# Two-layer streaming encoder, one core: half of layer 1's own modulation products go from TensorE to VectorE

## The chip, the cores and the metric

The kernel runs on one core of a Trainium2 chip. The time is device microseconds of one execution, taken as the median over several runs. The profile is one further execution, recorded with a time for every instruction.

## The reference

Two layers of an encoder work on 288 tokens of width 1024 at once: 256 of a first chunk and 32 of a later one. Cut to what matters here:

```python
def trunk_layer(x, c, params, past, conv_prefix):
    mod = jax.nn.silu(c) @ w_mod + b_mod            # (1024,) @ (1024, 6 * 1024), one c for each of the two groups
    shift1, scale1, gate1, shift2, scale2, gate2 = [m[:, None, :] for m in jnp.split(mod, 6, axis=-1)]
    h = rms_norm(x, g1) * (1 + scale1) + shift1
    y, rows = token_mixers(h, w_in, ..., w_out, past)   # input projection, four mixers, gates, output projection
    x = x + gate1 * y
    h = rms_norm(x, g2) * (1 + scale2) + shift2
    f, conv_state = conv_ffn(h, w_up, w_conv, b_conv, w_down, conv_prefix)
    return x + gate2 * f, ...
```

All is float32. `rope` turns queries and keys of two mixers by position: each row is multiplied by a cosine, its partner row by a sine, and both are added.

## The kernel before

**Layout.** Features lie on partitions, tokens on the free axis: eight tiles of 128 features by 288 tokens. Every weight matrix comes as pieces of 128x1024 (512 KB) through a ring of four slots `raw`. ScalarE rounds a piece to its high part `whi`, GpSimd takes `wlo` = `raw` - `whi` (line 596), and TensorE makes three matmuls for each 128x128 block: high by high, high by low, low by high. A high part is made when the piece four before it is done on TensorE.

**Order.** Each engine has its own program, written out by hand; they meet in semaphores. Each layer has these stages: the input projection, the mixers and the gates (tiles `t`, in the order of `TILES`), the output projection, the up projection with its convolution, and the down projection ("down stage", eight tiles `m` of three pieces each).

**Modulation.** `w_mod` of one layer is twelve blocks of 512 columns. A block is two *pairs*; a pair is 1 MB in `mraw`, four row tiles of 128x512. TensorE multiplies each with 32 columns of `cpad`, which holds silu(c), in float32: `mod_quad` (lines 648 to 655), four matmuls of 32x512 that write to the four quarters of bank 5 (`MOD_BANK`) and add up there. The two columns of `cpad` that aren't zero pick the rows of the block. Layer 0's first four blocks are computed ahead of all. Layer `l`'s other eight ("own") blocks follow as pairs 0 to 15 behind the tiles 8, 10, ... 38, and in layer 0 the first four blocks of layer 1 as pairs 16 to 23. SyncE loads a pair when the one before has been read.

**Rotation.** `swap(n)` is a matmul on TensorE with a permutation, which puts the partner rows in a bank; `rotate(n)` on VectorE (lines 1806 to 1818) multiplies and adds and raises `roped`. Swaps 0, 1, 2 stand behind tile 4 and use banks 4, 3, 5. Behind tile 6 TensorE has the matmul of line 1065, which spreads the rotated key and waits for `roped` 1. On VectorE the loop over the first six tiles scales each tile when TensorE is done with it; `rotate(0)` stands in that loop behind tile 4 (position 3), `rotate(1)` behind the loop, so behind the scaling of tile 6, and `rotate(2)` with tile 7. Line 1077 on TensorE waits for small weights that VectorE writes after `rotate(2)`.

**Down stage.** TensorE (lines 1205 to 1216) takes tile `m` into bank `m % 2`. For each tile VectorE (lines 2219 to 2225) runs `add_back` (line 1782), then in layer 0 `u_low`: a copy, the wait for ScalarE's square, the addition of squares (line 1668), and `ol`, the low part of the next layer's scaled input (line 1802). ScalarE makes square and `oh` (lines 1289, 1295). Layer 1 begins on TensorE with `first_tile`: four blocks, the sum of squares over partitions (line 668), four blocks. SyncE loads the raw pieces in twos (lines 530 to 535), each two when the low part of the piece three before is ready.

Of the kernel before, what the change touches and what calls it, by code (L numbers as in the profile page):

```python
# [20 lines left out]
F32 = mybir.dt.float32  # L21
F32R = mybir.dt.float32r
ALU = mybir.AluOpType
# [30 lines left out]
SWAP_AT = {4: (0, 1, 2), 22: (3,), 24: (4,), 26: (5,), 28: (6,)}  # L54
SWAP_BANK = (4, 3, 5, 4, 4, 4, 4)
# [12 lines left out]
MOD_BLOCKS = NMOD // 4  # L68
Q_IN, Q_GATE, Q_BRANCH, Q_OUT, Q_UP = 0, 26, 58, 66, 74
# [133 lines left out]
def encoder(nc, x_fm, mod_first, mod_vecs, c_fm, stream, vecs, consts, final_g, keys_t, vals, kidx_t, logf_past, w_sp_t,  # L203
            y_fm, o_proj, o_ki, o_vb, o_logf, o_conv):
    with ExitStack() as ctx:
# [41 lines left out]
        hup, _, n3 = place("hup", [P, KT, CC], F32, at=proj_at + n + n2)  # L247
# [27 lines left out]
        conv, _, _ = place("conv", [P, 4, CC], F32, at=kv_at)  # L275

# [16 lines left out]
        shifts, _, _ = place("shifts", [P, NI, 2], F32)  # L293
        ctx.enter_context(nc.sbuf_tensor("fence", [P, top[0] - base + 64], mybir.dt.uint8))
# [122 lines left out]
        y_ready = sem("y_ready")  # L417
        fin = [sem(f"final{i}") for i in range(6)]
# [28 lines left out]
        def mod_pairs(l):  # L447

            return MOD_PAIRS if l + 1 < DEPTH else MOD_B_PAIRS
# [33 lines left out]
        def _(sp):  # L483
# [12 lines left out]
            for l in range(DEPTH):  # L496
# [31 lines left out]
                def out_rounds():  # L528

                    with sp.Fori(0, (NSTEP - S_OUT) // 4) as r:  # L530
                        for q in (S_OUT, S_OUT + 2):
                            sp.wait_ge(lo_ready, upto(l, lo_ready, r * 4 + (q - 2)))
                            for j in range(2):
                                slot = slot_for(l, q + j)
                                sp.dma_start(raw[:, slot, :], rounds[l, r * 2 + (NMOD + q + 1) // 2, j]).then_inc(raw_loaded[slot], 16)

                def load_mod(n):

                    sp.wait_ge(mod_read, upto(l, mod_read, n))
                    sp.dma_start(mraw[:], rounds[l, NIN // 2 + n].rearrange("s p n -> p s n")).then_inc(mod_loaded, 32)  # L540
# [37 lines left out]
                out_rounds()  # L578
# [61 lines left out]
        def _(pe):  # L640
# [7 lines left out]
            def mod_quad(bank, j, half, pieces):  # L648

                for g in range(4):  # L650
                    at = 32 * (4 * half + g)
                    i = mm(ps[32 * g:32 * g + 32, bank, :], cpad[:, at + 30 - 2 * j:at + 62 - 2 * j],  # L652
                           pieces[g // 2][:, (g % 2) * 512:(g % 2 + 1) * 512], start=(j + half == 0), stop=True,
                           skip_group_check=True)
                i.then_inc(mod_read, 1)
# [32 lines left out]
            for l in range(DEPTH):  # L688
                def mod_pair(n):

                    pe.wait_ge(mod_loaded, upto(l, mod_loaded, 32 * (n + 1)))
                    m = n - MOD_B_PAIRS
                    if m == 0:
                        pe.wait_ge(mod_ready, upto(l, mod_ready, 1))
                    k = n if m < 0 else m
                    mod_quad(MOD_BANK, k // 2, k % 2, [mraw[:, i, :] for i in range(2)])
# [66 lines left out]
                def swap(n):  # L763
# [5 lines left out]
                    pe.wait_ge(bank_free[i % 2], taken(l, i // 2 + 1))  # L769
                    if n == 3:  # L770
# [261 lines left out]
                for q, tile in enumerate(TILES):  # L1032
# [99 lines left out]
                    for n in range(mod_pairs(l)):  # L1132
                        if mod_step(n) == t:
                            mod_pair(n)
# [505 lines left out]
        def _(dve):  # L1640
            V = nc.vector
            V.memset(cpad[:], 0.0).then_inc(c_ready, 1)

# [81 lines left out]
            for l in range(DEPTH):  # L1725
# [270 lines left out]
                for tile in TILES:  # L1996
# [131 lines left out]
                    if t == mod_step(MOD_B_PAIRS - 1) + 1:  # L2128
                        mod_take(MOD_BANK, upto(l, mod_read, MOD_B_PAIRS))
# [251 lines left out]
```

## Time and profile before

| | us |
|---|---|
| median of 3 runs | 1114.75 |
| lowest, highest | 1114.19, 1116.99 |
| span of the profiled execution | 1111.5 |
| its own total time | not listed |
| TensorE busy | 1086.6 (98%) |
| GpSimd busy | 699.3 (63%) |
| ScalarE busy | 596.6 (54%) |
| VectorE busy | 554.5 (50%) |

The span goes from the first to the last instruction; the time of a run also has what lies around it, so it is a few microseconds longer. The engines run at the same time, so their busy times don't add up. A matmul's end in the profile is modelled, and matmuls overlap: the distance from one start to the next says what one takes.

### The profile page before, as it was taken

The page shows a single profiled execution, that of the slowest core. Times are in us where ns is not written, and L with a number is a line of the kernel's source. Part 1 is how long each engine was busy: PE and PEld are TensorE (multiplying, and loading weights), DVE is VectorE, ACT ScalarE, POOL GpSimd, SP SyncE. Part 2 cuts the span into 40 slices and gives each one's busy share as a digit, 9 for nine tenths or more (in the row PEclk, how much of TensorE's full clock was granted, in tenths as well). Part 3 has the DMA queues.
Part 4 walks back from the last instruction along what each step waited for, and adds up shares of the span by engine and source line. Part 5 has one row for each costly group of instructions (what it writes and reads, how often), then busy time and mean ns, then how long its engine had stood idle before and what let it go on. Part 6 is the DMA issues. An engine that isn't in the chain of part 4 may idle for free.

```text
span 1111.5 us, 23055 instructions
## 1 busy us (share of the span) xinstructions
PE 1086.6 (98%) x8290; PEld 991.6 (89%) x8290; DVE 554.5 (50%) x1337; ACT 596.6 (54%) x1114; POOL 699.3 (63%) x319
## 2 busy tenths in 40 slices
PE   5999999999999999999999999999999999999996
PEld 2887888788899999999998788888999999999996
DVE  4557433455266755553247662454626775555212
ACT  3564545445447766565456544445554676565542
POOL 0874544445567887778877445444657788777882
PEclk9999999999999999999999999999999999999999
DMA  9955646756654355445566555574634435444541
GB/s 358 355 209 223 231 160 232 264 195 226 225 189 153 129 184 180 152 155 185 186 209 244 217 205 186 209 244 164 208 124 136 172 121 189 164 174 152 189 163 74
DMA packets 85695, 214.97 MB, mean 193 GB/s; under 512 B 13336, under 2 KB 33376, under 8 KB 85360
## 3 DMA queue, kind: packets, MB, share of 16 engines
q1 hardware_dynamic: 85616, 213.88, 54.1%
q8 instruction: 54, 0.88, 0.3%
q14 instruction: 25, 0.20, 0.1%
HBM read 208.80 MB, written 5.05 MB: 192 GB/s over the span
## 4 chain that ended last, share of the span: by engine, by line
PE 72%; issue 11%; POOL 8%; DVE 4%; DMA 2%; ACT 2%; SPq 1%; POOLq 0%; DVEq 0%; ACTq 0%
PE ps L720 11%; PE ps L716 11%; PE ps L717 11%; PE ps L755 8%; PE ps L756 7%; POOL wlo L596 7%; PE ps L757 7%; PE ps L652 2%; PE ps L708 2%; PE ps L707 2%; PE ps L706 2%; PE ps L1172 2%; DMA raw<-stream 1%; DVE hup L1737 1%; DMA first<-mod_first 1%
## 5 line engine op out<-in xcount | busy, mean ns | idle before, releaser
L596 POOL TENSOR_TENSOR wlo<-raw,whi 128x1024 fp32r<-128x1024 f32 x282 | 675.0, 2398 | 361.2 <-ACT whi L1266 303.3
L1266 ACT ACTIVATE whi<-raw 128x1024 fp32r<-128x1024 f32 x202 | 211.4, 1053 | 86.1 <-PE ps L720 62.6
L755 PE MATMUL ps<-hh,whi 128*128 128x288 f32 x816 | 249.3, 306 | 0.8 <-ACT gb L1348 0.6
L756 PE MATMUL ps<-hl,whi 128*128 128x288 f32 x816 | 241.8, 296 | 0.0
L757 PE MATMUL ps<-hh,wlo 128*128 128x288 f32 x816 | 241.3, 296 | 0.0
L755 PEld LDWEIGHTS ps<-hh,whi 128*128 128x128 f32 x816 | 153.7, 188 | 38.6 <-issue 35.5
L717 PE MATMUL ps<-ol,whi 128*128 128x290 f32 x576 | 156.9, 297 | 0.0
L716 PE MATMUL ps<-oh,whi 128*128 128x290 f32 x576 | 156.7, 297 | 0.0
L756 PEld LDWEIGHTS ps<-hl,whi 128*128 128x128 f32 x816 | 153.9, 189 | 0.0
L757 PEld LDWEIGHTS ps<-hh,wlo 128*128 128x128 f32 x816 | 153.7, 188 | 0.0
L716 PEld LDWEIGHTS ps<-oh,whi 128*128 128x128 f32 x576 | 108.9, 189 | 0.0
L717 PEld LDWEIGHTS ps<-ol,whi 128*128 128x128 f32 x576 | 108.7, 189 | 0.0
L1573 ACT ACTIVATE conv<-ps,vec 128x290 f32<-128x290 f32 x88 | 52.2, 594 | 96.2 <-DVE ps L2172 96.2
L1348 ACT ACTIVATE gb<-ps,vec 128x288 f32<-128x288 f32 x64 | 32.1, 502 | 131.8 <-PE ps L757 131.8
L716 PE MATMUL ps<-fah,whi 128*128 128x290 f32 x352 | 95.9, 297 | 0.0
L717 PE MATMUL ps<-fal,whi 128*128 128x290 f32 x352 | 95.8, 297 | 0.0
L720 PE MATMUL ps<-oh,wlo 128*128 128x290 f32 x576 | 90.0, 299 | 0.0
L2174 DVE SCALAR_TENSOR_TENSOR conv<-ps,vec,conv 128x290 f32<-128x290 f32 x88 | 45.7, 519 | 80.0 <-ACT tail L1577 80.0
L1273 ACT ACTIVATE whi<-raw 128x1024 fp32r<-128x1024 f32 x80 | 84.7, 1059 | 0.0
L720 PEld LDWEIGHTS ps<-oh,wlo 128*128 128x128 f32 x576 | 82.2, 189 | 0.0
L716 PEld LDWEIGHTS ps<-fah,whi 128*128 128x128 f32 x352 | 66.6, 189 | 0.0
L717 PEld LDWEIGHTS ps<-fal,whi 128*128 128x128 f32 x352 | 66.6, 189 | 0.0
(289 smaller groups left out, 1914.6 us busy)
## 6 DMA issues: line engine op xcount, KB each, us to landing
raw<-stream SPq DMA_DIRECT2D x228, 512.0 KB, 4.3
mraw<-stream SPq DMA_DIRECT2D x40, 1024.0 KB
raw<-stream SPq DMA_DIRECT2D x88, 128.0 KB, 4.8
raw<-stream SPq DMA_DIRECT2D x24, 384.0 KB, 5.4
first<-mod_first SPq DMA_DIRECT2D x16, 512.0 KB, 11.5
raw<-stream SPq DMA_DIRECT2D x28, 256.0 KB, 5.0
o_proj<-proj SPq DMA_DIRECT2D x12, 288.0 KB
kvk<-keys_t SPq DMA_DIRECT2D x6, 512.0 KB, 3.8
```

Source lines behind the costliest of these rows:

```text
L596: nc.gpsimd.tensor_tensor(wlo[:, slot, :], raw[:, slot, :], whi[:, slot, :].bitcast(F32), ALU.subtract).then_inc(lo_ready, 1)
L716: mm(out, whi[:, slot, i * P:(i + 1) * P], high, start=(i == 0 and first), stop=False)
L717: mm(out, whi[:, slot, i * P:(i + 1) * P], low, start=False, stop=False)
L720: last = mm(out, wlo[:, slot, i * P:(i + 1) * P], high, start=False, stop=(i == len(terms) - 1 and final))
L755: mm(out, whi[:, slot, w], high, start=(i == 0), stop=False)
L756: mm(out, whi[:, slot, w], low, start=False, stop=False)
L757: last = mm(out, wlo[:, slot, w], high, start=False, stop=(i == len(terms) - 1))
L1266: A(whi[:, slot, :], raw[:, slot, :], ACT.Copy).then_inc(hi_ready, 1)
L1273: A(whi[:, slot, :], raw[:, slot, :], ACT.Copy).then_inc(hi_ready, 1)
L1348: A(gb[:, g % GB, :], ps[:, t % 2, 0:T], ACT.Sigmoid if g in DIRECT else ACT.Identity, bias=vec[:, v:v + 1]).then_inc(bank_free[t % 2], 1)
L1573: A(conv[:, u, :], ps[:, bank, 2:2 + CC], ACT.Identity, scale=vec[:, at(V_CONV + 2 * 2 * FT + g * FT)], bias=vec[:, at(V_CB + g * FT)])
L2174: conv_link(V.scalar_tensor_tensor(conv[:, u, :], up[:, 1:1 + CC], w[1], conv[:, u, :], ALU.mult, ALU.add))
```

## The change

Blocks 4 to 7 of layer 1's eight own blocks (pairs 8 to 15) are computed in layer 0's down stage, two pairs to a block, 1 MB each as before, called side pairs 0 to 7. VectorE multiplies each row tile with the value of silu(c) on its partition and adds over the eight row tiles, for both groups of tokens, in banks 2 and 3; the last addition writes to `side_sums`. TensorE then adds over the partitions with a column of ones. It does this for two blocks at a time, ahead of down tile 4 of layer 0 and behind tile 8 of layer 1. As bank 5 now holds sums from layer 0's down stage on, swap 2 goes to bank 3, stands behind tile 6 in both layers, and waits for `roped` 2, since swap 1 uses bank 3 too. SyncE's loads of the down stage are written out, with the loads of the side pairs between them; a side pair has `mraw` or the place of `conv`, which is free when `fal` is complete.

```diff
-SWAP_AT = {4: (0, 1, 2), 22: (3,), 24: (4,), 26: (5,), 28: (6,)}
-SWAP_BANK = (4, 3, 5, 4, 4, 4, 4)
+SWAP_AT = {4: (0, 1), 6: (2,), 22: (3,), 24: (4,), 26: (5,), 28: (6,)}
+SWAP_BANK = (4, 3, 3, 4, 4, 4, 4)
...
+SIDE_BLOCKS = 4
+SIDE_LOADS = {8: (1,), 10: (2,), 12: (3,), 16: (4,), 18: (5,), 20: (6,), 22: (7,)}
...
-            return MOD_PAIRS if l + 1 < DEPTH else MOD_B_PAIRS
+            return MOD_PAIRS if l + 1 < DEPTH else own_pairs(l)
+
+        def own_pairs(l):
+
+            return MOD_B_PAIRS - (2 * SIDE_BLOCKS if l else 0)
+
+        def side_pair(i):
+
+            return side_w if i % 2 else mraw
...
+                def load_side(i):
+
+                    if i >= 2:
+                        sp.wait_ge(side_turn, 4 * (i - 1))
+                    n = MOD_B_PAIRS - 2 * SIDE_BLOCKS + i
+                    sp.dma_start(side_pair(i)[:], rounds[1, NIN // 2 + n].rearrange("s p n -> p s n")).then_inc(side_loaded[i % 2], 16)
+
+                def down_pairs():
+
+                    for q in range(S_DOWN, NSTEP, 2):
+                        sp.wait_ge(lo_ready, upto(l, lo_ready, q - 2))
+                        for j in range(2):
+                            slot = slot_for(l, q + j)
+                            sp.dma_start(raw[:, slot, :], rounds[l, (NMOD + q + 1) // 2, j]).then_inc(raw_loaded[slot], 16)
+                        if q - S_DOWN == 8:
+                            sp.wait_ge(fal_ready, upto(l, fal_ready))
+                        for i in SIDE_LOADS.get(q - S_DOWN, ()):
+                            load_side(i)
...
-                out_rounds()
+                if l:
+                    out_rounds(NSTEP)
+                else:
+                    sp.wait_ge(mod_read, upto(l, mod_read))
+                    load_side(0)
+                    out_rounds(S_DOWN)
+                    down_pairs()
...
+                def add_side_blocks(b):
+
+                    pe.wait_ge(side_turn, 8 * (b + 2))
+                    for g in range(4):
+                        row = 2 * (MOD_B_PAIRS // 2 - SIDE_BLOCKS + b + g // 2) + g % 2
+                        i = mm(ps[32 * g:32 * g + 32, MOD_BANK, :], one_pad[:, 31 - row:63 - row], side_sums[:, g // 2, g % 2, :],
+                               start=(b == 0), stop=True, skip_group_check=True)
+                    i.then_inc(side_added, 1)
...
+                    if n == 2:
+                        pe.wait_ge(roped, upto(l, roped, 2))
                     if n == 3:
                         pe.wait_ge(v_tok, upto(l, v_tok, 1))
...
+                            if l and n == 0:
+                                add_side_blocks(2)
                             mod_pair(n)
...
+                    if l == 0 and m == 4:
+                        add_side_blocks(0)
                     for c in range(3):
...
+            V.memset(one_pad[:, 0:31], 0.0)
+            V.memset(one_pad[:, 32:63], 0.0)
+            V.memset(one_pad[:, 31:32], 1.0)
...
+                def add_side_pair(i):
+
+                    dve.wait_ge(side_loaded[i % 2], 16 * (i // 2 + 1))
+                    if i == 4:
+                        dve.wait_ge(side_added, 1)
+                    for c in range(4):
+                        k = 4 * (i % 2) + c
+                        w = side_pair(i)[:, c // 2, c % 2 * 512:(c % 2 + 1) * 512]
+                        if k:
+                            dve.wait_ge(side_turn, 8 * (i // 2) + k)
+                        for g in range(2):
+                            total = ps[:, 2 + g, :]
+                            by = cpad[:, 32 * k + 30 + g:32 * k + 31 + g]
+                            if k == 0:
+                                s = V.tensor_scalar(total, w, by, None, ALU.mult)
+                            else:
+                                s = V.scalar_tensor_tensor(side_sums[:, i // 2 % 2, g, :] if k == KT - 1 else total, w, by, total,
+                                                           ALU.mult, ALU.add)
+                        s.then_inc(side_turn, 1)
+
+                if l + 1 < DEPTH:
+                    add_side_pair(0)
                 for m in range(KT):
                     dve.wait_ge(piece_done, upto(l, piece_done, done(S_DOWN + 3 * m + 2)))
                     add_back(m, DOWN_TILE + m, 40, (0, TP + 2))
                     if l + 1 < DEPTH:
                         u_low(1, m, DOWN_TILE + m)
+                        if m + 1 < 2 * SIDE_BLOCKS:
+                            add_side_pair(m + 1)
```

The engines' rows below give line, operation, operands and shape; a semaphore in brackets is what the row waits for. Line numbers of the changed kernel are its own.

First TensorE in layer 1, from the end of tile 6 to the start of tile 7, before:

```order
L706 MATMUL ps<-oh,whi 128x290
L707 MATMUL ps<-ol,whi 128x290
L708 MATMUL ps<-oh,wlo 128x290
L1065 MATMUL ps<-proj,cst 128x288 [waits roped]
L755 MATMUL ps<-hh,whi 128x288 [waits hl_ready,lo_ready,bank_free0]
```

and the same place of the changed kernel:

```order
L758 MATMUL ps<-oh,whi 128x290
L759 MATMUL ps<-ol,whi 128x290
L760 MATMUL ps<-oh,wlo 128x290
L833 MATMUL ps<-proj,cst 128x288 [waits roped,bank_free1]
L1119 MATMUL ps<-proj,cst 128x288 [waits roped]
L807 MATMUL ps<-hh,whi 128x288 [waits hl_ready,lo_ready,bank_free0]
```

The swap (L833) has come in ahead of the key's matmul (L1065, now L1119), with a wait for `roped` of its own.

Next VectorE in layer 0's down stage, from one add-back to the next, before:

```order
L1782 SCALAR_TENSOR_TENSOR x<-ps,mod,x 128x256 [waits piece_done]
L1782 SCALAR_TENSOR_TENSOR x<-ps,mod,x 128x32
L1791 COPY ps<-x 128x288 [waits ul_ready,bank_free1]
L1668 TENSOR_TENSOR ps<-ps,work 128x288 [waits squares_added,squared,dve_own]
L1802 SCALAR_TENSOR_TENSOR ol<-ps,norm_a,oh 128x256 [waits uh_ready]
L1802 SCALAR_TENSOR_TENSOR ol<-ps,norm_a,oh 128x32
L1782 SCALAR_TENSOR_TENSOR x<-ps,mod,x 128x256 [waits piece_done]
```

and in the changed kernel, where the last rows of tile 2 and the side pair behind them are:

```order
L1863 SCALAR_TENSOR_TENSOR ol<-ps,norm_a,oh 128x256 [waits uh_ready]
L1863 SCALAR_TENSOR_TENSOR ol<-ps,norm_a,oh 128x32
L2296 SCALAR_TENSOR_TENSOR ps<-side_w,cpad,ps 128x512 [waits side_turn,side_loaded1]
L2296 SCALAR_TENSOR_TENSOR ps<-side_w,cpad,ps 128x512
L2296 SCALAR_TENSOR_TENSOR ps<-side_w,cpad,ps 128x512 [waits side_turn]
L2296 SCALAR_TENSOR_TENSOR ps<-side_w,cpad,ps 128x512
L2296 SCALAR_TENSOR_TENSOR ps<-side_w,cpad,ps 128x512 [waits side_turn]
L2296 SCALAR_TENSOR_TENSOR ps<-side_w,cpad,ps 128x512
L2296 SCALAR_TENSOR_TENSOR side_sums<-side_w,cpad,ps 128x512 [waits side_turn]
L2296 SCALAR_TENSOR_TENSOR side_sums<-side_w,cpad,ps 128x512
L1843 SCALAR_TENSOR_TENSOR x<-ps,mod,x 128x256 [waits piece_done]
```

Eight operations of 128x512, in four links of two, have come between `ol` of one tile and the add-back of the next.

Last TensorE in layer 0's down stage of the changed kernel, between down tiles 3 and 4; before, the matmuls of the two tiles follow each other:

```order
L769 MATMUL ps<-fal,whi 128x290
L772 MATMUL ps<-fah,wlo 128x290 [waits lo_ready]
L772 MATMUL ps<-fah,wlo 128x290 x6
L746 MATMUL ps<-side_sums,one_pad 32x512 [waits side_turn,bank_free0]
L746 MATMUL ps<-side_sums,one_pad 32x512 x3
L768 MATMUL ps<-fah,whi 128x290 [waits hi_ready]
```

The group of four with its wait for `side_turn` (16, so side pairs 0 to 3) stands ahead of tile 4.

## Rows read from the trace of the kernel before

**Rows 1.** The page: busy time, and GB/s in 40 equal slices

```profile
PE 1086.6 (98%) x8290; PEld 991.6 (89%) x8290; DVE 554.5 (50%) x1337; ACT 596.6 (54%) x1114; POOL 699.3 (63%) x319
...
GB/s 358 355 209 223 231 160 232 264 195 226 225 189 153 129 184 180 152 155 185 186 209 244 217 205 186 209 244 164 208 124 136 172 121 189 164 174 152 189 163 74
```

**Rows 2.** Waits of TensorE, whole span: us in total, times, longest

```profile
PE ps L652 <- DMA first<-mod_first: 11.3, 3, 10.4
...
PE ps L1077 <- DVE small L2012: 0.2, 1, 0.2
```

**Rows 3.** Chain of waits, 690 to 900 us: start, us, what

```profile
734.53 1.00 PE ps L652 x8
735.53 0.33 PE ps L755
```

**Rows 4.** Chain of waits, 584 to 640 us

```profile
585.83 1.17 PE ps L779 x4
```

**Rows 5.** Timeline of TensorE, layer 0, end of tile 6: start, us

```profile
55.10 0.75 PE L1065 MATMUL ps<-proj,cst 32*128 32x288 f32 x2
```

**Rows 6.** Timeline of VectorE, the same place

```profile
55.21 0.22 DVE L1773 TENSOR_SCALAR shifts<-ps,cst 128x2 f32<-128x2 f32 x1 [1.40 <-PE ps L708]
...
56.62 0.46 DVE L1818 TENSOR_TENSOR proj<-ps,scr 128x288 f32<-128x288 f32 x1
```

**Rows 7.** Timeline of TensorE, layer 1, end of tile 6

```profile
593.39 0.75 PE L1065 MATMUL ps<-proj,cst 32*128 32x288 f32 x2
```

**Rows 8.** Timeline of VectorE, the same place

```profile
594.43 2.15 DVE L1817 TENSOR_TENSOR scr<-proj,cst 128x288 f32<-128x288 f32 x1
596.61 0.46 DVE L1818 TENSOR_TENSOR proj<-ps,scr 128x288 f32<-128x288 f32 x1
```

**Rows 9.** Timeline of GpSimd, the same place

```profile
593.87 4.95 POOL L596 TENSOR_TENSOR wlo<-raw,whi 128x1024 fp32r<-128x1024 f32 x2
```

**Rows 10.** Timeline of VectorE, layer 0's down stage

```profile
516.33 0.63 DVE L1802 SCALAR_TENSOR_TENSOR ol<-ps,norm_a,oh 128x256 fp32r<-128x256 f32 x2
...
527.13 0.64 DVE L1782 SCALAR_TENSOR_TENSOR x<-ps,mod,x 128x256 f32<-128x256 f32 x2 [2.88 <-PE ps L720]
...
531.92 0.47 DVE L1668 TENSOR_TENSOR ps<-ps,work 128x288 f32<-128x288 f32 x1 [3.65 <-ACT work L1289]
532.48 0.65 DVE L1802 SCALAR_TENSOR_TENSOR ol<-ps,norm_a,oh 128x256 fp32r<-128x256 f32 x2
536.00 0.64 DVE L1782 SCALAR_TENSOR_TENSOR x<-ps,mod,x 128x256 f32<-128x256 f32 x2 [2.88 <-PE ps L720]
...
571.47 0.64 DVE L1782 SCALAR_TENSOR_TENSOR x<-ps,mod,x 128x256 f32<-128x256 f32 x2 [2.88 <-PE ps L720]
```

**Rows 11.** Timeline of ScalarE, the same stage

```profile
531.40 0.43 ACT L1289 ACTIVATE work<-x 128x288 f32<-128x288 f32 x1
531.74 0.71 ACT L1295 ACTIVATE oh<-x,norm_a 128x256 fp32r<-128x256 f32 x2
```

**Rows 12.** Groups of VectorE by line and form: busy us, mean ns

```profile
L1882 DVE SCALAR_TENSOR_TENSOR d_keep<-ps,d_keep 128x512 f32<-128x512 f32 x8 | 5.5, 684 | 13.3 <-ACT d_keep L1369 13.3
```

**Rows 13.** Timeline of VectorE, start of layer 1

```profile
575.04 0.47 DVE L1655 SCALAR_TENSOR_TENSOR ps<-ps,rstd 128x288 f32<-128x288 f32 x1 [1.17 <-ACT rstd L1301]
575.54 0.47 DVE L1656 SCALAR_TENSOR_TENSOR ps<-ps,rstd 128x288 f32<-128x288 f32 x1
...
579.38 0.82 DVE L1749 TENSOR_TENSOR ps<-x,ps 128x288 f32<-128x288 f32 x2
```

**Rows 14.** Timeline of TensorE, end of down tile 3

```profile
535.80 0.30 PE L716 MATMUL ps<-fah,whi 128*128 128x290 f32 x1
```

**Rows 15.** Waits, 500 to 575 us

```profile
PEld ps L668 <- DVE work L1668: 0.4, 1, 0.4
```

**Rows 16.** SyncE from 512 us; DMA rate, 516 to 524 us, 40 slices

```profile
511.83 0.85 SPq L535 DMA_DIRECT2D raw<-stream  x2
...
GB/s 21 0 0 0 0 0 0 164 82 205 287 328 430 266 369 328 369 430 451 410 348 430 266 143 20 0 0 0 0 0 0 0 0 0 0 246 287 328 410 348
```

More of the change, by code:

```diff
@@ L246, in encoder @@
         fal, _, n2 = place("fal", [P, FT, CC], F32R, at=proj_at + n)
-        hup, _, n3 = place("hup", [P, KT, CC], F32, at=proj_at + n + n2)
+        hup, hup_at, n3 = place("hup", [P, KT, CC], F32, at=proj_at + n + n2)
         assert n + n2 + n3 <= gates_at + gates_n - proj_at and n + n2 >= proj_n
@@ L275, in encoder @@
         conv, _, _ = place("conv", [P, 4, CC], F32, at=kv_at)
+        side_sums, _, n = place("side_sums", [P, 2, 2, 512], F32, at=hup_at)
+        assert n <= n3
+        side_w, _, _ = place("side_w", [P, 2, PIECE], F32, at=kv_at)
         lf, _, _ = place("lf", [8, T], F32)
@@ L293, in encoder @@
         shifts, _, _ = place("shifts", [P, NI, 2], F32)
+        one_pad, _, _ = place("one_pad", [P, 63], F32)
         ctx.enter_context(nc.sbuf_tensor("fence", [P, top[0] - base + 64], mybir.dt.uint8))
@@ L417, in encoder @@
         y_ready = sem("y_ready")
+        side_loaded = [sem(f"side_loaded{s}") for s in range(2)]
+        side_turn, side_added = sem("side_turn"), sem("side_added")
         fin = [sem(f"final{i}") for i in range(6)]
@@ L526, in _, with out_rounds @@
                 sp.dma_start(lfp[:], logf_past[l]).then_inc(vecs_loaded, 16)
-                def out_rounds():
-                    with sp.Fori(0, (NSTEP - S_OUT) // 4) as r:
+                def load_side(i):
[13 more added lines that the diff above has]
+                            load_side(i)
+                def out_rounds(last):
+                    with sp.Fori(0, (last - S_OUT) // 4) as r:
                         for q in (S_OUT, S_OUT + 2):
@@ L539, in load_mod @@
                     sp.wait_ge(mod_read, upto(l, mod_read, n))
+                    if l and n == 0:
+                        sp.wait_ge(side_turn, 8 * SIDE_BLOCKS)
                     sp.dma_start(mraw[:], rounds[l, NIN // 2 + n].rearrange("s p n -> p s n")).then_inc(mod_loaded, 32)
@@ L646, in turn, with mod_quad @@
                 return mm(out, in_, ident[0:k, 0:k], start=True, stop=True, is_transpose=True)
-            def mod_quad(bank, j, half, pieces):
+            def mod_quad(bank, j, half, pieces, first=True):
                 for g in range(4):
@@ L652, in mod_quad @@
                     i = mm(ps[32 * g:32 * g + 32, bank, :], cpad[:, at + 30 - 2 * j:at + 62 - 2 * j],
-                           pieces[g // 2][:, (g % 2) * 512:(g % 2 + 1) * 512], start=(j + half == 0), stop=True,
+                           pieces[g // 2][:, (g % 2) * 512:(g % 2 + 1) * 512], start=(first and j + half == 0), stop=True,
                            skip_group_check=True)
@@ L695, in mod_pair @@
                     k = n if m < 0 else m
-                    mod_quad(MOD_BANK, k // 2, k % 2, [mraw[:, i, :] for i in range(2)])
+                    mod_quad(MOD_BANK, k // 2, k % 2, [mraw[:, i, :] for i in range(2)], l == 0)
+                def add_side_blocks(b):
[5 more added lines that the diff above has]
+                    i.then_inc(side_added, 1)
                 def product(out, slot, wcols, terms, ready=None, before=0):
@@ L1133, in _ @@
                         if mod_step(n) == t:
+                            if l and n == 0:
+                                add_side_blocks(2)
                             mod_pair(n)
@@ L2128, in _ @@
                     if t == mod_step(MOD_B_PAIRS - 1) + 1:
-                        mod_take(MOD_BANK, upto(l, mod_read, MOD_B_PAIRS))
+                        mod_take(MOD_BANK, upto(l, mod_read, own_pairs(l)))
                     if t == mod_step(MOD_B_PAIRS - 1) + 2:
```

## Prediction

> **What bounds the kernel now.** I read the page's busy table first, then the waits of TensorE, then the chain of waits and the timelines around the places that the diff touches. TensorE is busy 98% of the span [rows 1]. Its waits are nearly all in the start (11.3 us for the first modulation weights); the wait at line 1077 in layer 1 is 0.2 us [rows 2]. So TensorE sets the time everywhere between: a matmul group taken from it is worth what lies between its start and the next start, and any new wait on it costs its full length. The question for each other engine is only whether it can be late for TensorE.
>
> **What is removed and added on TensorE.** Layer 1's pairs 8 to 15 are gone. A pair (four fp32 matmuls of 32x512) takes 1.00 us up to the next tile, and the tile's first matmul then 0.33 instead of the usual 0.14 us [rows 3]. In the chain of waits seven of the eight stand behind other short work, where that 0.2 us stays; one (rows 3) stands alone. Removed: 8 x 1.00 + 0.2 = 8.2 us. Added: two groups of the same form over the sums, one alone in the down stage (1.2 us) and one beside pair 0 of layer 1 (1.0 us): 2.2 us. Net 6.0 us to gain. At the wait for the small weights (line 1077) another 0.2 us goes, since TensorE will come there later than now, as follows.
>
> **The third swap, in both layers.** It moves from behind tile 4 to behind tile 6 and waits for `roped` 2, the second rotation. That rotation can't start before tile 6 is done, because VectorE scales that tile first. So TensorE now stands still from the end of tile 6 until scaling and rotation are over; behind it in its queue wait the key's spreading matmul, tile 7 and all the rest. Nothing covers this.
> - Layer 0: TensorE goes on at 55.10 today [rows 5]; VectorE scales from 55.21 and ends the rotation at 56.62 + 0.46 = 57.08 [rows 6]. All moves forward alike by the swap taken out of tile 4's end (1.17 us for two [rows 4], 0.58 each) and gets it back with the swap. Wait: 57.08 - 55.10 + 0.06 = 2.0 us.
> - Layer 1: TensorE goes on at 593.39 [rows 7], so at 592.81 without the swap. VectorE's product from two SBUF tensors began at 594.43 and took 2.15 us, against about 0.45 in layer 0, and ended just after GpSimd's `wlo` operation that began at 593.87 and lasts 2.4 us [rows 8, 9]. Moved forward by 0.58 us it begins at 593.85. If it gets in ahead of `wlo`, the rotation ends near 594.8: a wait of 2.0 us. If it comes after, it ends as now at 597.07: 597.07 + 0.06 - 592.81 = 4.3 us. A difference of 0.02 us decides, which I can't foretell; both ends are equally near, so I take the middle, 3.1 us, and keep both for the range. (The Trainium skill, SBUF - State Buffer, "SBUF: two separate sides", says that VectorE with two SBUF inputs and GpSimd lock a shared port pair for a whole instruction, whoever is first; the 2.15 us agrees.)
>
> **VectorE's products in the down stage.** One of the eight side pairs is eight operations of 128x512, in four links of two. VectorE's scalar_tensor_tensor of 128x512 takes 0.684 us [rows 12]. Two free operations start 0.09 us closer than one lasts (0.82 for two, where one of that size lasts 0.46), and a link to the next costs 0.03 (0.47 long, 0.50 apart) [rows 6, 13]. A link: 0.60 + 0.684 + 0.03 = 1.31; a side pair D = 4 x 1.31 = 5.25 us. The new ones have at most one tensor in SBUF besides PSUM, as the add-back `x<-ps,mod,x`, which lasts 0.64 us in every tile [rows 10] whatever GpSimd does. Bounds: 8 x 0.60 = 4.8 and 8 x 0.69 + 4 x 0.07 = 5.8 us. By the rule of the Trainium skill (VectorE: DVE Perf Modes, "The DRAIN you can't avoid") the next operation does not start until the pipe is empty, so eight times the whole 0.684 and 5.6 us per side pair; by that the sum below would be 1.4 us higher, at 1121.6. The pairs of operations in rows 13 start sooner than that, and I go by them.
>
> A down tile lasts 8.87 us (527.13 to 536.00) and VectorE works about 2.6 us of it, but it can't use the rest freely: in each tile it waits until ScalarE has squared at 531.40, adds at 531.92 and ends `ol` at 532.48 + 0.65 = 533.13, only then comes the side pair, and the next add-back is due at 536.00 [rows 10, 11].
>
> *Wait at tile 4.* TensorE takes the first group behind tile 3, at 535.80 [rows 14], and waits for side pairs 0 to 3; pair 3 stands behind tile 2's work. At best it runs from 533.13 to 538.4: a wait of 2.6 us. But pair 1 needs its own load. SyncE issues it behind the two loads at 511.83 [rows 16], and the queues fall idle at 516.2, after the first 0.2 us slice of rows 16. One more megabyte at some 350 GB/s (the best slices of the page [rows 1]) takes 3.0 us: it lands at about 519.2, while VectorE is ready at 516.33 + 0.63 = 517.0 [rows 10] and add-back 1 is due at 527.13 - 8.87 = 518.26. From there the chain is VectorE's and ScalarE's alone: D; add-back 0.65; square and `oh` 1.1 [rows 11]; `ol` 0.65; D; the same 2.4 again with 0.1 for the semaphores; D. That is 519.2 + 3 x 5.25 + 4.95 = 539.9, and a wait of 539.95 - 535.80 = 4.1 us. The bounds are 2.6 (landing early) and 5.4 us (landing 1.3 later). Late next are add-back and square of tiles 1 and 2, which hold nothing: bank and high part have three pieces of lead.
>
> *Wait between the layers.* Pair 7 stands ahead of add-back 7. In step again, it starts four tiles behind 533.13, at 568.6, ends at 573.9, and add-back 7, begun at 571.47 now [rows 10], is 2.4 us late. Behind it are the last square, the sum of squares and TensorE's matmul over it, which already waits 0.4 us for them now [rows 15]. Bounds 1.9 and 3.0 us by D.
>
> Nothing else should count. The constants' three memsets lie under the start's loads. The same eight megabytes leave layer 1 and come in layer 0's down stage, where the page's slices have 185 to 209 GB/s; two pieces and a side pair in 5.9 us are 355 GB/s, just what the best slice shows. A piece's high part is made three pieces (8.87 us) ahead, and GpSimd's 2.4 us come after it, so raw pieces have some 5 to 6 us of lead, so I cost that at nothing; it is a rival below. SyncE stands up to 5 us on `side_turn` ahead of its last side load, with the next layer's first pieces behind it, needed 8 us later.
>
> **Sum.** -8.2 + 2.2 - 0.2 + 2.0 + 3.1 + 4.1 + 2.4 = +5.4 us. It is made against the span of 1111.5 us, which becomes 1116.9. The profiled execution's own total isn't listed; between its span and the median of the three runs, 1114.75, lie 3.25 us, which stay. Forecast: 1120.2 us. With all bounds low it is +2.3 (1117.0), all high +8.5 us (1123.2).
>
> **The rivals.**
> 1. *VectorE keeps pace (not slower).* The two waits in the down stage don't come, because side pairs are short or start in the 3.65 us in which VectorE waits for ScalarE. It decides at D = 3.9 us for the wait at tile 4 and at 2.9 for the one between the layers. For it speaks VectorE's low load; against, the 0.684 row and the order. Time: 5.4 - 6.5 = -1.1, 1113.7 us. Chance 0.12.
> 2. *The swap's wait is given back*, because TensorE would soon wait for VectorE anyway, as at line 1077. Against: that wait is only 0.2 us. Time: 5.4 - 5.1 = +0.3, 1115.0 us. Chance 0.07.
> 3. *Both*, so that the removed work is the whole effect: 1114.75 - 6.2 = 1108.5 us. Chance 0.05.
> 4. *The loads collide.* Should the queues reach only 300 GB/s with the side loads between, each of seven rounds (2.1 MB in 7.0 us against 5.9) is 1.1 us late, and beyond the lead TensorE waits for raw pieces, some 4 us more: about 1124. For it: 355 leaves no room at all. Chance 0.10.
> Forecast as above: 0.66, of which 0.06 within 0.3% of before.
>
> **How the numbers follow.** 0.3% is 3.3 us, about what a measurement of this kernel can tell from no change. Slower by more: 0.60 + 0.10 = 0.70. Within: 0.06 + 0.12 + 0.07 = 0.25. Faster: 0.05. The range takes in rivals 1 and 2 and the forecast's bounds and leaves out rival 3 and most of rival 4: 1113.5 to 1123.5. The forecast's own range is 1117.0 to 1123.2.
>
> **What the profile after would show.** Matmuls over `mraw` fall by 32, with 8 over `side_sums` new. TensorE idle before the first `side_sums` group by 2.6 to 5.4 us, with the last product of a side pair as releaser; idle before the sum of squares at the layer's end by about 2.8 us in place of 0.4; idle before the moved swap by 2 us in layer 0 and by 2 or 4.3 in layer 1, released by the rotation. A product of 128x512 at 0.68 us. The forecast is wrong if VectorE takes side pairs in less than 4 us, if the side loads land much earlier or far later than 3 us behind the raw ones, or if something downstream was so slack that TensorE gets time back.

## The result and the profile after

The changed kernel takes 1131.72 us (median of 4 runs, 1127.31 to 1133.27), the kernel before 1114.47 us on the same chip (4 runs, 1113.99 to 1116.99): a ratio of 1.0143, with a 95% interval from 1.012 to 1.0165. It is slower by 17 us where I had forecast 5.4, and the time lies above the range of 1113.5 to 1123.5. Its profiled execution took 1133.27 us, with a span of 1131.5 us against 1111.5 before. The page's busy table and the line of TensorE's granted clock in 40 slices answer to [rows 1]:

```profile
PE 1092.8 (97%) x8242; PEld 1000.2 (88%) x8242; DVE 596.6 (53%) x1404; ACT 596.6 (53%) x1114; POOL 698.6 (62%) x319
...
PEclk9989999999999999999898999999999999999999
```

TensorE has 48 matmuls less (eight groups of 8 records removed, two added) and is busy for longer. The reason is in the second line: the clock falls in slices 3, 20 and 22, and these are the places of the change. TensorE's waits, for [rows 2] and [rows 15] (us in total, times, longest):

```profile
PE ps L833 <- DVE proj L1879: 6.6, 2, 4.1
PE ps L746 <- DVE side_sums L2296: 5.9, 1, 5.9
PE ps L711 <- DVE work L1729: 3.1, 3, 2.8
```

Line 833 is the moved swap, 746 the sums over partitions, 711 the sum of squares between the layers. All four waits that I forecast are there, with the releasers that I named. The timeline of the first, layer 0's swap (for [rows 5, 6]); L1878 is the product of two SBUF tensors:

```profile
56.27 0.92 DVE L1878 TENSOR_TENSOR scr<-proj,cst 128x288 f32<-128x288 f32 x1
...
57.22 0.46 DVE L1879 TENSOR_TENSOR proj<-ps,scr 128x288 f32<-128x288 f32 x1
57.82 0.91 PE L833 MATMUL ps<-proj,cst 128*128 128x288 f32 x2 [2.52 <-DVE proj L1879]
```

And in layer 1 (for [rows 7 to 9]). The product starts 0.15 us behind GpSimd's `wlo` and takes 2.51 us, so the upper of my two ends came:

```profile
614.77 4.86 POOL L639 TENSOR_TENSOR wlo<-raw,whi 128x1024 fp32r<-128x1024 f32 x2
614.92 2.51 DVE L1878 TENSOR_TENSOR scr<-proj,cst 128x288 f32<-128x288 f32 x1
...
617.46 0.46 DVE L1879 TENSOR_TENSOR proj<-ps,scr 128x288 f32<-128x288 f32 x1
618.06 1.30 PE L833 MATMUL ps<-proj,cst 128*128 128x288 f32 x2 [4.11 <-DVE proj L1879]
```

VectorE's timeline of the down stage (for [rows 10]), and TensorE's first group of sums behind it:

```profile
525.90 4.31 DVE L2296 SCALAR_TENSOR_TENSOR ps<-side_w,cpad,ps 128x512 f32<-128x512 f32 x6 [2.96 <-DMA side_w<-stream]
530.25 1.41 DVE L2296 SCALAR_TENSOR_TENSOR side_sums<-side_w,cpad,ps 128x512 f32<-128x512 f32 x2
531.57 0.64 DVE L1843 SCALAR_TENSOR_TENSOR x<-ps,mod,x 128x256 f32<-128x256 f32 x2
...
541.88 4.30 DVE L2296 SCALAR_TENSOR_TENSOR ps<-side_w,cpad,ps 128x512 f32<-128x512 f32 x6
546.22 1.41 DVE L2296 SCALAR_TENSOR_TENSOR side_sums<-side_w,cpad,ps 128x512 f32<-128x512 f32 x2
547.77 1.94 PE L746 MATMUL ps<-side_sums,one_pad 128*32 128x512 f32 x8 [5.86 <-DVE side_sums L2296]
```

Side pair 1 starts when its load lands and ends at 531.57, side pair 3 at about 547.6. One side pair is 5.7 us (525.90 to 531.57), not 5.25. The group of sums (four matmuls, two records each) takes 1.94 us here; its twin in layer 1, under the full clock, begins at 630.49 and the matmuls behind it at 631.37. The stretches behind the four waits show why (columns: stretch, its length, TensorE's busy time and matmuls, granted clock, share and rate of the DMA engines). First the wait at layer 0's swap, then the time behind each of the four waits:

```profile
55.00:57.80 2.80, 0.30 (x3) 1.00 0.50 154
57.80:64.60 6.80, 6.78 (x23) 0.53 0.35 108
...
545.90:552.70 6.80, 4.93 (x20) 0.53 0.98 335
...
590.30:597.10 6.80, 5.71 (x21) 0.53 0.30 92
...
617.60:624.40 6.80, 6.34 (x20) 0.53 0.48 154
```

The same places of the kernel before:

```profile
57.80:64.60 6.80, 6.80 (x59) 1.00 0.25 87
545.90:552.70 6.80, 6.80 (x53) 1.00 0.42 154
```

With each of the four waits (2.5 us or more) goes a stretch in which the granted clock is half (1.2 GHz in place of 2.4), 6.83 us long in this trace. The trace records the clock from 17.3 us on (before: 14.3). In that record the kernel before has one low stretch, at its very end. What such a stretch costs is in TensorE's timeline, where the last slow and the first full matmuls of such a stretch stand together: starts 0.24 us apart, then 0.14 us:

```profile
552.22 0.45 PE L768 MATMUL ps<-fah,whi 128*128 128x290 f32 x1
552.46 0.45 PE L769 MATMUL ps<-fal,whi 128*128 128x290 f32 x1
552.70 0.44 PE L768 MATMUL ps<-fah,whi 128*128 128x290 f32 x1
552.94 0.40 PE L769 MATMUL ps<-fal,whi 128*128 128x290 f32 x1
553.18 0.30 PE L768 MATMUL ps<-fah,whi 128*128 128x290 f32 x1
553.32 0.29 PE L769 MATMUL ps<-fal,whi 128*128 128x290 f32 x1
```

So a low stretch does 0.135/0.24 = 56% of the work and loses 0.44 of its length: 4 x 6.83 x 0.44 = 12.0 us. With the waits (6.6 + 5.9 + 2.8 - 0.4 that was there before = 14.9) and the 6.2 us that the removed work gives, -6.2 + 14.9 + 12.0 = +20.7 us. That counts some time twice: by the record of the clock, two of the stretches begin while TensorE still waits (1.4 us before the end of the wait at tile 4, 0.7 us between the layers). Without these 2.1 us the clock costs 0.44 x 25.2 = 11.1 us, and the sum is +19.8, against 20.0 between the two spans.

That gave two theories for the runs. **C**: a wait of TensorE costs its length and then what the low stretch behind it takes. **W**: waits cost their own length only, and the low clock goes with something else that the change brought.

### The profile page after: what moved, and what is told of

Read it like the earlier page. It is cut to its first block, busy times and chain, and to the rows that moved or that the text cites. A ratio compares the mean times of both kernels' runs of the same rounds, so it can differ in the third digit from the quotient of the medians.

```text
span 1131.5 us, 22962 instructions
## 1 busy us (share of the span) xinstructions
PE 1092.8 (97%) x8242; PEld 1000.2 (88%) x8242; DVE 596.6 (53%) x1404; ACT 596.6 (53%) x1114; POOL 698.6 (62%) x319
## 4 chain that ended last, share of the span: by engine, by line
PE 58%; issue 16%; POOL 15%; DVE 5%; DMA 3%; ACT 2%; SPq 1%; POOLq 0%; DVEq 0%; ACTq 0%
POOL wlo L639 15%; PE ps L807 8%; PE ps L808 7%; PE ps L809 7%; PE ps L768 6%; PE ps L769 6%; PE ps L772 6%; PE ps L760 2%; PE ps L759 2%; PE ps L758 2%; PE ps L695 2%; DVE ps L2296 1%; DMA raw<-stream 1%; PE ps L1228 1%; PE ps L689 1%
## 5 line engine op out<-in xcount | busy, mean ns | idle before, releaser
L1395 ACT ACTIVATE proj<-ps,cst 128x288 f32<-128x288 f32 x38 | 19.0, 500 | 96.3 <-PE ps L809 96.2
```

## The experiments

Waits and spans below are those of the profiled executions; times and ratios are of medians, to the kernel before on the same chip. Differences to the changed kernel (1131.72 us) are between medians of different sets of runs; the kernel before had 1113.7 to 1114.5 us in all of them.

**The swap alone.** The kernel before, with nothing but the third swap moved; all modulation stays on TensorE.

```diff
-SWAP_AT = {4: (0, 1, 2), 22: (3,), 24: (4,), 26: (5,), 28: (6,)}
-SWAP_BANK = (4, 3, 5, 4, 4, 4, 4)
+SWAP_AT = {4: (0, 1), 6: (2,), 22: (3,), 24: (4,), 26: (5,), 28: (6,)}
+SWAP_BANK = (4, 3, 3, 4, 4, 4, 4)
...
+                    if n == 2:
+                        pe.wait_ge(roped, upto(l, roped, 2))
```

> The kernel before with one part of the change alone: swap 2 behind tile 6, in bank 3, with its wait for the second rotation. No side pairs. Theory C (each new wait of TensorE of 2.5 us or more is followed by a stretch of some 6.8 us at half the granted clock, in which about 3 us are lost): two waits, 2.5 and 4.1 us, and two low stretches, so +12.6 us, ratio about 1.011, mean granted clock near 0.992. Rival W (a wait costs its length, and the low stretches of the changed kernel come from the side pairs' load on VectorE and the queues): +6.6 us, ratio about 1.006, clock as before (0.998).

Measured: 1124.95 us against 1114.33, ratio 1.0075 (1.0047 to 1.0103), +10.6 us. Its waits:

```profile
PE ps L781 <- DVE proj L1820: 6.7, 2, 4.1
PE ps L911 <- ACT vt L1366: 1.5, 1, 1.5
```

The low stretches are 3.41 us behind layer 0's swap and 6.83 us behind layer 1's. The kernel before has 0.5 us of wait where L911 has 1.5, so the new waits alone explain 6.7 to 7.7 us; with 0.44 x 10.24 = 4.5 for the clock it is 11 to 12, and the spans are 12.0 apart. This part of the change, which takes no work from TensorE and adds none, loses more than half of what the whole change does.

**TensorE kept busy in the waits.** The changed kernel, with matmuls whose result nobody reads placed where TensorE would wait (10 ahead of tile 4's sums, 5 between the layers, 4 and 7 at the swaps).

```diff
+            def stay_awake(n):
+                for _ in range(n):
+                    mm(ps[:, 4, 0:T], cst[:, C_ONE:C_ONE + P], cst[:, C_COSA:C_COSA + T], start=True, stop=True)
...
+                    if n == 1:
+                        stay_awake(5)
...
+                        pe.wait_ge(roped, upto(l, roped, 1))
+                        stay_awake(7 if l else 4)
...
+                        stay_awake(10)
```

> The changed kernel, and TensorE multiplies constants into a bank that nobody reads while it would stand still: 4 and 7 such matmuls ahead of the moved swap, 10 ahead of the first sums group, 5 ahead of the sum of squares between the layers. The waits stay as long as they were. Theory C: the low stretches go, 4 x 3 = 12 us come back, about 1120 us, ratio near 1.005, clock near 0.998. Rival W (the clock falls for another cause, or the low stretches cost little): 1131 us or more, since the matmuls are only added, ratio 1.014 or above.

Measured: 1121.19 us, ratio 1.006 (1.0038 to 1.0082), 10.5 us less than the changed kernel; the span is 1117.2, 14.3 less. It has no low stretch but the one at its end, and a mean clock of 0.998 as the kernel before. The place of the first sums, with the extra matmuls (L722; one has two records, and 18 of the 20 are in this view) ahead of it:

```profile
537.65 4.53 PE L722 MATMUL ps<-cst 128*128 128x288 f32 x18
542.37 1.06 PE L751 MATMUL ps<-side_sums,one_pad 128*32 128x512 f32 x8 [0.19 <-DVE side_sums L2306]
```

The group of sums takes 1.06 us and not 1.94. The time in the waits is nearly all still spent: at the four places, the distances from the start of TensorE's last matmul of its own work to the start of the awaited one add up to 14.2 us, against 16.5 in the changed kernel's trace. So 2.2 of the 14.3 us are shorter waits, and 12.1 are left for the low clock, where 11.1 to 12.0 were worked out above. (The profiled execution took 1119.04 us here, under its median, and 1133.27 us there, over it, so the medians lie only 10.5 us apart.) Theory W has no place for such a gain from matmuls that are only added: this run separates the two theories most plainly, and W falls.

**The swap one tile later.** The changed kernel with the swap behind tile 7, whose matmuls cover the rotation.

```diff
-SWAP_AT = {4: (0, 1), 6: (2,), 22: (3,), 24: (4,), 26: (5,), 28: (6,)}
+SWAP_AT = {4: (0, 1), 7: (2,), 22: (3,), 24: (4,), 26: (5,), 28: (6,)}
```

> The changed kernel with swap 2 one tile later, behind tile 7, when the second rotation is long over. Theory C: both swap waits (2.5 and 4.1 us) and two of four low stretches go, up to 1 us of new wait for the small weights at tile 8: 12.6 - 1 = 11.6 us less than the changed kernel, about 1120 us, ratio near 1.005. Rival W: 6.6 - 1 = 5.6 us less, about 1126 us, ratio near 1.010.

Measured: 1118.9 us, ratio 1.0021 (1.0004 to 1.0038), 12.8 us less than the changed kernel, where C expected 11.6 and W 5.6. Both waits at the swap and both low stretches behind them are gone, and no later wait takes their place:

```profile
PE ps L746 <- DVE side_sums L2296: 5.4, 1, 5.4
PE ps L711 <- DVE work L1729: 3.1, 3, 2.8
```

**The first sums one tile later.** The changed kernel with TensorE's first group ahead of down tile 5 instead of 4; VectorE's wait before it overwrites the sums moves with it.

```diff
-                    if l == 0 and m == 4:
+                    if l == 0 and m == 5:
...
-                    if i == 4:
-                        dve.wait_ge(side_added, 1)
...
+                        if (i, c) == (5, 3):
+                            dve.wait_ge(side_added, 1)
```

> The changed kernel with the first sums group one tile later, ahead of down tile 5, and VectorE's wait for it moved to the last link of side pair 5. Theory C: the 5.9 us wait and one of four low stretches go, the other three stay: 8.9 us less than the changed kernel, about 1123 us, ratio near 1.0075. Rival W: 5.9 us less, about 1126 us. Rival V (VectorE is so far behind after the late load of side pair 1 that the wait only moves to another place of the down stage): little is won, 1129 us or more.

Measured: 1120.88 us, ratio 1.0052 (1.003 to 1.0074), 10.8 us less than the changed kernel, where C expected 8.9 and W 5.9, with 5.9 us of wait gone and no low stretch there. The other three waits are as they were (6.7 in two, and 3.0), but two of the low stretches behind them are 3.41 us instead of 6.83. How long a stretch lasts behind the same wait changes from trace to trace: 3.41 us, 6.83, and once 10.24. The spread of the changed kernel's own runs goes with it: the clock is 0.990 in the run of 1127.31 us and 0.986 in the one of 1133.27, some 9 us more at half clock, which is 4 of the 6 us between them.

**Half of each side pair in VectorE's idle time.** The changed kernel; the first two links of a side pair run between the copy of u's low half and the square sums, where VectorE waits for ScalarE.

```diff
-                        u_low(1, m, DOWN_TILE + m)
-                        if m + 1 < 2 * SIDE_BLOCKS:
-                            add_side_pair(m + 1)
+                        pair_on = m + 1 < 2 * SIDE_BLOCKS
+                        u_low(1, m, DOWN_TILE + m, (lambda: add_side_pair(m + 1, (0, 1))) if pair_on else None)
+                        if pair_on:
+                            add_side_pair(m + 1, (2, 3))
...
```

> The changed kernel with each side pair cut in two: its first two links (4 of 8 operations) run between VectorE's copy of u's low half and the addition of the square sums, where VectorE waits for ScalarE anyway (7.6 us at down tile 7), the last two links after the square sums. Theory C (a wait of TensorE costs its length and then a stretch at half the granted clock): the last pair ends about 3 us earlier, so the wait between the layers (2.5 to 2.8 us) and its low stretch (about 3 us lost) go; the wait at tile 4 may grow by about 1.2 us, since add-backs come later there. 1131.7 - 2.5 - 3.0 + 1.2 = 1127.4 us. Theory W (waits cost only their length): 1131.7 - 2.5 + 1.2 = 1130.4 us, the low stretches as many as in the changed kernel.

Measured: 1124.5 us (1121.55 to 1126.63), ratio 1.0095 (1.0075 to 1.0114), below both figures (C 1127.4, W 1130.4). The wait between the layers has gone; the one at tile 4 is 5.7 us and did not grow by the 1.2 us that both had added. The swap in layer 1 waits 2.5 us and not 4.1, and with layer 0's 2.1 that is 2.0 us less, most likely by another phase of the engines, since the edit is in another stage: this time VectorE's product began 0.55 us ahead of GpSimd and took 0.91 us:

```profile
605.01 0.91 DVE L1880 TENSOR_TENSOR scr<-proj,cst 128x288 f32<-128x288 f32 x1
605.56 4.88 POOL L639 TENSOR_TENSOR wlo<-raw,whi 128x1024 fp32r<-128x1024 f32 x2
605.95 0.46 DVE L1881 TENSOR_TENSOR proj<-ps,scr 128x288 f32<-128x288 f32 x1
```

So both ends of that term were real. This trace also has a low stretch of 3.41 us in the start, at 33 to 36 us behind a wait of 0.5 us, and none behind the 2.1 us wait of layer 0's swap. In the next run's trace the same wait is 2.1 us too and has a low stretch of 3.41 us behind it.

**Side pair 1's load earlier.** The changed kernel, the load issued at down step 6.

```diff
-SIDE_LOADS = {8: (1,), 10: (2,), 12: (3,), 16: (4,), 18: (5,), 20: (6,), 22: (7,)}
+SIDE_LOADS = {6: (1,), 10: (2,), 12: (3,), 16: (4,), 18: (5,), 20: (6,), 22: (7,)}
...
-                        if q - S_DOWN == 8:
+                        if q - S_DOWN == 6:
```

> The changed kernel with side pair 1's load issued two down steps earlier, so that it lands about 7 us earlier and VectorE's 2.96 us wait for it goes. If the wait at tile 4 (5.9 us) is that load plus VectorE's own work, it falls to about 3.0 us and its low stretch stays: 1131.7 - 2.9 = 1128.8 us. Rival: the wait at tile 4 is VectorE's work alone, and what the load gives is taken up by ScalarE's lateness (the 3.66 us wait for a square behind it): no change, 1131.7 us.

Measured: 1126.25 us, ratio 1.0097 (1.0076 to 1.0118), 5.5 us less than the changed kernel. The wait at tile 4 is 3.2 us, 2.7 less, as expected from the load; 2.9 us less in all were expected. Two of the four low stretches are 3.41 us here, which is the other 3 us.

```profile
PE ps L746 <- DVE side_sums L2296: 3.2, 1, 3.2
```

**A constant in place of the per-partition scalar.** The changed kernel, with 0.5 in the 32 x 2 side operations where the value of silu(c) was read from SBUF; what is left out is the product with silu(c) of those four blocks. The other of the two lines, not shown, is changed in the same way.

```diff
-                                s = V.tensor_scalar(total, w, by, None, ALU.mult)
+                                s = V.tensor_scalar(total, w, 0.5, None, ALU.mult)
```

> The changed kernel with a constant in place of the per-partition scalar in the 32 side operations; the modulation sums of the four blocks are then those of a constant input, no longer the reference's. Theory P (the scalar read from memory is what makes a 512-wide operation last 0.752 us and not 0.684): the operations fall to about 0.69 us, a side pair from 5.7 to 5.2 us, the wait at tile 4 from 5.9 to about 4.4 us, the wait between the layers from about 2.8 to 2.3 us; time about 1129.5 us. Rival: the operations last 0.75 us as before, and the form of the operation or its operands in PSUM are what cost it.

Measured: 1130.16 us in one run. VectorE's groups by form, first of the changed kernel, then of this one:

```profile
L2296 DVE SCALAR_TENSOR_TENSOR ps<-side_w,cpad,ps 128x512 f32<-128x512 f32 x24 | 16.9, 752 | 3.2 <-DMA side_w<-stream 3.0
...
L1943 DVE SCALAR_TENSOR_TENSOR d_keep<-ps,d_keep 128x512 f32<-128x512 f32 x8 | 5.5, 684 | 12.3 <-ACT d_keep L1427 12.3
```

```profile
L2296 DVE SCALAR_TENSOR_TENSOR ps<-side_w,ps 128x512 f32<-128x512 f32 x24 | 15.5, 691 | 3.0 <-DMA side_w<-stream 2.7
```

Theory P holds: the scalar read from memory costs 0.06 us in each operation of this size, and the form and the operands in PSUM are the same in both. The row that I took the duration from [rows 12] has a constant there. The wait at tile 4 falls from 5.9 to 4.2 us and the one between the layers from 2.8 to 2.3.

**All three moves together.** Side pairs cut in two, first sums ahead of tile 5, swap behind tile 7 (the three diffs above in one).

> The changed kernel with three edits: the side pairs cut in two as in e5_fold, the first four blocks' sums on TensorE ahead of down tile 5 instead of 4, and the second swap behind tile 7 instead of 6. Theory C: no wait of TensorE over 1 us is new and no low stretch stands away from the end, so the saved sums show whole: 8 groups removed less 2 added, 1114.3 - 6.0 = 1108.3 us, ratio about 0.995. Rival V (VectorE has too much to do in the down stage, wherever the waits are put): VectorE comes late at another place, TensorE waits 2 us or more there and loses 3 us more at the low clock: 1113 us or more.

Measured: 1109.64 us (8 runs, 1107.66 to 1112.92) against 1114.27, ratio 0.9952 (0.9936 to 0.9967). The saved sums show at last. The expectation of 1108.3 us, with no new wait over 1 us, did not quite come: one wait of the change is left, with a low stretch of 3.41 us behind it, as the rival had it, though not at its 1113 us:

```profile
PE ps L711 <- DVE work L1729: 3.0, 3, 2.7
```

It is still VectorE's: it waits 7.68 us for side pair 1's load, later 3.44 us for side pair 4's, and has no gap from there to the end of the layer.

**And the two loads earlier.**

```diff
-SIDE_LOADS = {8: (1,), 10: (2,), 12: (3,), 16: (4,), 18: (5,), 20: (6,), 22: (7,)}
+SIDE_LOADS = {6: (1,), 10: (2,), 12: (3,), 14: (4,), 18: (5,), 20: (6,), 22: (7,)}
```

> The kernel of e6_all with two side loads issued one slot earlier: pair 1's at down step 6 instead of 8, pair 4's at 14 instead of 16. In e6_all VectorE still waits 7.7 us and 3.4 us for these two loads, is busy without a gap from the second to the end of layer 0, and TensorE waits 2.7 us for it between the layers, with one low stretch of 3.41 us behind. Theory C: with the loads in time VectorE ends layer 0 at least 2.7 us earlier, the wait and its low stretch (about 1.5 us lost) go: 1109.6 - 2.7 - 1.5 = 1105.4 us, ratio about 0.992. Theory W: the wait alone goes: 1106.9 us, and the low stretch stays. Rival: the loads, put closer to the stream of raw pieces, make these late (SyncE waits for pair 2's end before it issues pair 4's load), TensorE stalls for ScalarE's halves instead: 1109.6 us or more.

Measured: 1106.8 us (6 runs, 1105.89 to 1107.8) against 1113.7, ratio 0.9935 (0.9922 to 0.9948). By the median alone this is W's 1106.9 and not C's 1105.4, but W kept the low stretch and the trace has none: the clock is 1.00 up to the stretch at the end. In its list, TensorE's waits are down to what the kernel before has ([rows 2]) and some tenths:

```profile
PE ps L695 <- DMA first<-mod_first: 11.2, 2, 10.7
PE ps L1278 <- ACT work L1347: 0.8, 1, 0.8
PE ps L1228 <- ACT oh L1366: 0.7, 2, 0.3
PE ps L1131 <- DVE small L2075: 0.6, 1, 0.6
```

```profile
500.00:572.00 72.00, 72.00 (x538) 70.99 (x537) 60.75 (x114) 34.93 (x52) 58.05 (x25) 1.00 0.83 287
```

TensorE (first pair after the length) is busy for all of the down stage's 72 us at a clock of 1.00, with VectorE (third pair) at 60.75 us. This version beats both kernels by what the change removes: 6.9 us of medians, 6.5 of spans, where 6.0 to 6.2 were worked out.

**One account for all.** Taking from each profiled span the change's own waits (those of L833, L746 and the longest of L711; in the run of the swap alone L781 and 1.0 us of L911) and 0.44 of the time at half clock away from the end and outside these waits, as the trace records the granted clock:

| kernel | span | waits | half clock | left |
|---|---|---|---|---|
| changed | 1131.5 | 15.3 | 25.2 | 1105.1 |
| matmuls in the waits | 1117.2 | 13.1 | 0 | 1104.1 |
| swap behind tile 7 | 1117.1 | 8.2 | 9.5 | 1104.7 |
| sums ahead of tile 5 | 1118.9 | 9.7 | 12.2 | 1103.8 |
| side pairs in two | 1119.7 | 10.3 | 15.3 | 1102.7 |
| load 1 early | 1124.7 | 12.2 | 19.6 | 1103.9 |
| constant | 1128.4 | 13.1 | 21.8 | 1105.7 |
| three moves | 1110.0 | 2.7 | 3.4 | 1105.8 |
| and loads early | 1105.0 | 0 | 0 | 1105.0 |
| swap alone | 1123.5 | 7.7 | 10.2 | 1111.3 |

In the second row the waits are those of the changed kernel less the 2.2 us from above. The nine kernels with the moved sums come to 1104.5 us on average, where 1111.5 - 6.2 = 1105.3 was to be expected, and the swap alone to 1111.3 where before is 1111.5. Terms of wait and clock together, and no third one, carry the 26.5 us between the changed kernel's span and the best version's, to within 2.6 us in each kernel and 1.5 us in all but one.

## Why the prediction was wrong

**What was right.** The sign (0.70 for slower), the four places of the waits with their releasers, what the removed and added groups are worth (6.2 us; 6.5 in the best version's span), and that VectorE's place in the order, not its load, makes it late. The number is wrong for a reason that none of the rivals had.

**The step that failed** is the sentence "any new wait on it costs its full length". It costs more: with each of the four waits TensorE went on at half its clock. No term of the sum had that, though two things lay in reach. In the trace of before, a group of four matmuls (eight records) of 128x512 right behind the start's wait of 10.41 us takes 1.94 us, as the sums at tile 4 do in the changed kernel, and one of the same form at 15.44 takes 1.06, as the sums under the full clock do:

```profile
10.41 1.94 PE L652 MATMUL ps<-first,cpad 128*32 128x512 f32 x8 [10.41 <-DMA first<-mod_first]
15.44 1.06 PE L652 MATMUL ps<-first,cpad 128*32 128x512 f32 x8
```

And the Trainium skill says (TensorE: Matmul & The Clock Gate, "Part 1: The HAM clock gate (the "warmup" mystery)") that a gate halves the clock of an idle TensorE until it has worked again for some time. The runs agree with that rule, at 2.3 to 5.9 us of waiting. The missing term is 11.1 us of the 14.6 by which the span and the forecast for it (1116.9) differ (the median is 11.5 us above the forecast of 1120.2, since the profiled execution is the longest of the four); keeping TensorE busy in the waits takes 14.3 us from the span, 12.1 of them by the clock.

**Terms that were mis-sized**, 3.3 us together:
- The wait at tile 4, 4.1 forecast, 5.9 measured. Three side pairs of 5.7 us and not 5.25 are 1.4 us of it, and that is the scalar read from memory (24 operations of 0.06 us): with a constant the wait is 4.2. The load of side pair 1 landed 7.4 us after its issue; 16.6 us ahead of TensorE's group was forecast, 16.0 came (541.91 - 525.90), another 0.6; the steps between took 4.6 us and not 4.95, which gives 0.4 back. With the load a slot earlier the wait is 3.2.
- Layer 1's swap, 3.1 forecast as the middle of two ends, 4.1 measured: the upper end. Another phase gives 2.5.
- Layer 0's swap, 2.0 forecast, 2.5 measured: the rotation's own product took 0.92 us, not 0.45. GpSimd's `hl` operations ran beside it, but they did before as well, so what made it longer is not shown.
- Between the layers, 2.4 more than the 0.4 of before, 2.8 in all: as forecast.

**The Trainium skill's rule on VectorE's pipe** (VectorE: DVE Perf Modes, "The DRAIN you can't avoid"), weighed in the prediction: the operations last 0.752 us, but in a link they start closer (1.41 us for two, so 0.66 apart). By whole durations a side pair would be 8 x 0.75 = 6.0 us; it was 5.7. The second operation of a link does not wait for the end of the first, against the rule. The rule's forecast of 5.6 us for a side pair came nearer than the prediction's 5.25, but by luck, since the longer operations made up for it.

**The rivals.** That VectorE keeps pace (1) did not come about with this order; it does once half a side pair goes where VectorE waits anyway, its loads are early and its sums are asked for a tile later. That the swap's wait is given back (2) is wrong: with the swap behind tile 7, 14.4 us of span go, 6.6 of the swap's waits, 0.5 at tile 4, and most of the rest with the clock (17.1 us less of it at half speed). The loads did not collide for TensorE (4): no wait of it for raw pieces in any of the traces. VectorE waited 2.96 us for side pair 1's, where the prediction's own figures give 2.2 (519.2 - 517.0).

**Left open.** Why the swap alone brings a 1.5 us wait for ScalarE at L911, where before it was 0.5, why layer 0's rotation took 0.47 us longer, and what decides whether a low stretch lasts 3.41 or 6.83 us behind the same wait. No run was made for any of these.

## What to carry to other kernels

Where one engine is the bound at 98%, don't price a new wait on it by its length: look in the trace for what its clock does behind a gap, and price both; here a wait of 2.5 us cost up to 5.5 (2.5 and 0.44 x 6.83). A slow group behind a wait can show it where the record of the clock does not reach. Ask of each wait whether one more tile of work can stand ahead of it: moving the swap by a tile and the sums by a tile cost nothing and were worth 12.8 and 10.8 us. Before work is given to an engine with idle time, find what it waits for in that time, and put the new work there, with its loads a step earlier than they seem to be needed.

## What the runs showed of the hardware

- With a wait of TensorE of 2.3 us or more came, in every trace here that left it empty, a stretch of 3.41 or 6.83 us at half clock (in one trace 10.2 us, at layer 1's swap), with the same matmuls 0.24 instead of 0.135 us apart. It began between 1.7 us before the end of the wait and 1.6 us after it. A wait of 2.1 us did so in one trace and not in another. Waits of 0.8 to 1.5 us did not; one low stretch in a kernel's start stands behind a wait of 0.5 us. Behind the start's wait of 10.41 us, where the clock is not recorded, a group of matmuls took 1.94 us that takes 1.06 later.
- The same waits filled with matmuls whose result nobody reads brought no low stretch.
- A VectorE operation of 128x512 with its scalar read from SBUF lasts 0.75 us, with a constant 0.69.
- VectorE's product of two SBUF tensors of 128x288 lasted 0.91 us where it began ahead of GpSimd's `wlo`, and 2.51 us where it began 0.15 us behind it.
